# Receptance and gate input projected with the own tokens as weights, and the token ahead of them on VectorE, ScalarE and GpSimd

## The edit

- The panels of `xg` and `r` are loaded in another order of columns (from the same weights), and the projection takes the 64 own tokens as weights and moves 256 or 512 weight columns; the results are copied by ScalarE and turned like the gates.
- The token ahead of the own ones is projected elsewhere: VectorE multiplies the panels of `xg` and of the first half of `r` by that token's feature and adds them up; for the second half of `r` ScalarE scales and GpSimd adds. TensorE sums these accumulators over the partitions (`xg_prev`, `r_prev`), and VectorE puts the results in place. A slot is loaded again only when these engines have used it as well.
- The norm of queries and keys is exp(-0.5 ln x) on ScalarE in place of a square root there and a reciprocal on VectorE.
- Two chunks of the gates run before `g2`, and the numbers of filler units are changed.

```diff
-FILLS |= {"fv0": 3, "fv1": 3, "fv2": 3, "fv3": 3, "o": 4, "nrk": 1}
+FILLS |= {"fv0": 2, "fv1": 2, "fv2": 2, "fv3": 2, "o": 1, "nrk": 1}
 for _l in range(1, LEVELS):
-    FILLS |= {f"{n}_{_l}": 1 for n in ("x0", "x1", "x2", "x3", "z0", "z1", "z2", "z3")}
+    FILLS |= {f"{n}_{_l}": 1 for n in ("x0", "x1", "x2", "x3", "z0", "z2")}
...
+                    if BEFORE[i] in PREV:
+                        n = PREV.index(BEFORE[i]) + 1
+                        if n <= 6:
+                            sp.wait_ge(s["prev_part"], n)
+                        else:
+                            sp.wait_ge(s["prev_scaled"], KW * (n - 6))
...
+            acc = own_last["r1"]
+            for k in range(1, KD):
+                pool.wait_ge(s["prev_scaled"], k + 1)
+                if k > 1:
+                    pool.wait_ge(s["prev_added"], k - 1)
+                pool.tensor_tensor(acc, scaled[0] if k == 1 else acc, scaled[k % 2], ADD).then_inc(s["prev_added"], 1)
...
-            with_last = lambda k: hn[:, k, OWN - 1:S]
-            def shifted_own(names, panels):
-                ...
-                    for k in range(KD):
-                        last = mm(b[:, j % per * (CH + 1):(j % per + 1) * (CH + 1)], w[:, k * P:(k + 1) * P], with_last(k),
-                                  start=k == 0, stop=k == KD - 1)
-                        ...
-                        if k % 4 == 3:
-                            yield
+            def gate_lora_in():
+                b = use("xg_raw0")
+                for k in range(KD):
+                    ...
+                    last = mm(b[halves[k % 2], 0:2 * P], mine(k), two_wide(at.n - 1)[:, k % GW, :, :], start=k < 2,
+                              stop=k >= KD - 2)
+                    ...
+                    if k % 4 == 3:
+                        yield
+            def last_sums(name, accs, n):
+                b = begin(name)
+                pe.wait_ge(s["prev_part"], n)
+                if name == "r_prev":
+                    pe.wait_ge(s["prev_added"], KD - 1)
+                for i, acc in enumerate(accs):
+                    for q in halves:
+                        last = mm(b[q, i:i + 1], acc[:, q], ones[:, 0:1], start=True, stop=True)
...
-            fillers = [shifted_own(["xg"], 2), shifted_own(["r0", "r1"], PAIRS), gate_lora(), narrow("gates", mine),
+            fillers = [gate_lora_in(), narrow("r", mine, turn_before=("xg", 0), turn_last=False),
+                       narrow("gates", mine, turn_before=("r", 1), turn_last=False, chunks=(0, 1)), gate_lora(),
+                       narrow("gates", mine, chunks=range(2, 8)),
...
-            go(aqk, aqk, ACT.Sqrt).then_inc(s["qk_root"], 1)
+            own.link(go(aqk, aqk, ACT.Ln))
+            go(aqk, aqk, ACT.Exp, scale=-0.5).then_inc(s["qk_root"], 1)
...
+            def scale_last(n):
+                for k in range(scales.n, scales.n + n):
+                    ...
+                    if k >= 2:
+                        act.wait_ge(s["prev_added"], max(k - 2, 1))
+                    go(split(scaled[k % 2], 4), four_wide(i)[:, k % KW, :, :], ACT.Copy, scale=hn[:, k, OWN - 1:OWN])\
+                        .then_inc(s["prev_scaled"], 1)
...
+                if j < 4:
+                    scale_last((4, 4, 2, 2)[j])
...
+            def last_token(n):
+                for name, tiles, k in steps[done_steps.n:done_steps.n + n]:
+                    ...
+                    if k:
+                        ins = v_.scalar_tensor_tensor(acc, w, h_k, acc, MUL, ADD)
+                    else:
+                        ins = v_.tensor_scalar(acc, w, h_k, None, MUL)
...
             merge(0, "ma0")
+            last_token(4)
             merge(0, "ma1")
+            last_token(4)
...
+            last_token(6)
             merge(0, "ma2")
+            last_token(6)
             merge(0, "ma3")
             dve.wait_ge(s["qk_root"], 1)
-            link(v_.reciprocal(aqk, aqk))
...
                 dve.sem_inc(work_read(f"mak{g}"), 1)
+                last_token(3)
```

More of the change, by code:

```diff
@@ L67 @@
 ORDER = (["lw", "la"] + ["k"] * 4 + ["w2a2"] + ["k"] * 4 + ["v"] * 8 + ["ak"] * 2 + ["av"] * 2
-         + ["aq"] * 8 + ["xg"] * 2 + ["r"] * 8 + ["g2"] + ["gates"] * 32 + ["att_o"] * 8 + ["rwkv_o"] * 8
+         + ["aq"] * 8 + ["xg"] * 2 + ["r"] * 8 + ["gates"] * 8 + ["g2"] + ["gates"] * 24 + ["att_o"] * 8 + ["rwkv_o"] * 8
          + (["mix"] * 4 + ["xk"]) * 4 + ["xv"] + ["xq"] * 4 + ["xv"] * 3 + ["xo"] * 4 + ["ffn"] * (2 * KF))
@@ L79 @@
 UNIT_AT = (46, 61, 62)
-NARROW = {"aq": (2, KD), "gates": (8, KD), "att_o": (4, 8), "rwkv_o": (4, 8), "mix": (4, KD), "xq": (1, KD), "xo": (4, XH),
+NARROW = {"aq": (2, KD), "xg": (1, KD), "r": (2, KD), "gates": (8, KD), "att_o": (4, 8), "rwkv_o": (4, 8), "mix": (4, KD), "xq": (1, KD), "xo": (4, XH),
           "ffn": (2 * KF // 4, KD), "out": (2, KF)}
@@ L85 @@
 KW = PW // NC
+GW = PW // (2 * P)
 CHUNK0 = {}
@@ L116 @@
 USES = (["lora", "k0", "k1"] + [f"lora2_{p}" for p in range(PAIRS)] + ["k2", "k3", "v0", "v1", "v2", "v3", "akv"]
-        + narrow_uses("aq") + ["xg", "r0", "r1", "g2"] + narrow_uses("gates") + narrow_uses("att_o") + narrow_uses("rwkv_o")
+        + narrow_uses("aq") + ["xg_raw0", "r_raw0", "xg0", "r_raw1", "r0"] + narrow_uses("gates")[:3] + ["g2"]
+        + narrow_uses("gates")[3:] + narrow_uses("att_o") + narrow_uses("rwkv_o")
         + ["mix_raw0", "xk0", "mix_raw1", "mix0", "mix_raw2", "xk1", "mix_raw3", "mix1", "xv0", "xv1"] + narrow_uses("xq")
@@ L125 @@
          + [f"mak{g}" for g in range(4)] + ["rot_q", "rot_k", "v_T"] + [f"fb{j}" for j in range(3)]
-         + ["sc0", "sc1"] + [f"fk{j}" for j in range(3)] + [f"fv{j}" for j in range(4)] + ["pT0", "pT1", "o"])
+         + ["xg_prev", "sc0", "sc1"] + [f"fk{j}" for j in range(3)] + [f"fv{j}" for j in range(4)]
+         + ["r_prev", "pT0", "pT1", "o"])
 for _l in range(1, LEVELS):
@@ L139 @@
     FILLED[_name] = _n
-FILL_EVENTS = [(8, "xg", 0), (24, "r", 0), (24, "xg_act", 0), (40, "r", 1), (44, "g2", 0)]
-_n = 44
+FILL_EVENTS = [(4, "xg_raw", 0), (6, "xg", 0), (12, "r_raw", 0), (20, "r_raw", 1), (22, "r", 0), (32, "xg_act", 0),
+               (40, "g2", 0)]
+_n = 20
 for _name in ("gates", "att_o"):
@@ L147 @@
         FILL_EVENTS.append((_n, _name, _c))
+        if (_name, _c) == ("gates", 1):
+            _n += 4
         if _name == "gates" and _c % 2:
@@ L155, in used_before @@
     n = FILLED[step]
-    return AT_PANEL["xg"][0] + (n // 4 if n <= 44 else 11 + (n - 44) // 2)
+    return AT_PANEL["xg"][0] + (n // 2 if n <= 36 else 18 if n < 40 else 19 + (n - 40) // 2)
 JOINS = [used_before("bonus") + RING + n for n in (1, 2, 3)] + [used_before("w0") + RING + n for n in (4, 5)]
@@ L162 @@
           AT_PANEL["xo"][-1] + 16]
+PREV = AT_PANEL["xg"] + AT_PANEL["r"]
 LATE = len(JOINS)
@@ L228 @@
 xs_shift xs_exp xs_prob xp_out xo_out h3_ready h3_sq h3_sum h3_ms h3_root hn3_ready ffn_silu hid_ready final stored
-w_hi w_lo w_lo_pool quarter_used xhi_ready xlo_ready dve_step act_step""".split()
+w_hi w_lo w_lo_pool quarter_used prev_part prev_moved prev_scaled prev_added xhi_ready xlo_ready dve_step act_step""".split()
 def block_kernel(nc, a, out):
@@ L328, in block_kernel @@
         halves = (slice(0, HD), slice(HD, P))
+        four_wide = lambda i: slot(i).rearrange("p (n k f) -> p k n f", n=4, k=KW)
+        two_wide = lambda i: slot(i).rearrange("p (n k f) -> p k n f", n=2, k=GW)
+        scaled = (flat(nrk), flat(yc))
+        own_last = {"xg": flat(usb)[:, 0:2 * P], "r0": flat(state), "r1": flat(wsb)}
         pcol = lambda name, i=0: par[:, AT[name] + i:AT[name] + i + 1]
@@ L352, in _ @@
                 src = a["panels"][i] if i < SHARED else a["out_panels"][i - SHARED]
-                if i == PANELS - 1:
+                if i in PREV:
+                    n = 2 if i in AT_PANEL["xg"] else 4
+                    g, j = divmod(AT_PANEL["r"].index(i), 4) if n == 4 else (0, AT_PANEL["xg"].index(i))
+                    i0 = AT_PANEL["r"][4 * g] if n == 4 else AT_PANEL["xg"][0]
+                    src = a["panels"][i0:i0 + n][:, :, j * PW // n:(j + 1) * PW // n].rearrange("n p w -> p n w")
+                    sp.dma_start(split(slot(i), n), src).then_inc(panel_full[SLOT[i]], 16)
+                elif i == PANELS - 1:
                     sp.dma_start(slot(i)[:, 0:PW // 2], src[:, 0:PW // 2]).then_inc(s["last_half"], 16)
@@ L447, in turn @@
                 pe.wait_ge(s["raw_out"], n + 1)
-                for i in range(NC // CH):
+                for i in range((2 * P if name == "xg" else NC) // CH):
                     at = (c % 2) * NC // P + i // 2
@@ L452, in turn, with narrow @@
                 last.then_inc(s["turned"], 1)
-            def narrow(name, tokens, ready=None, turn_before=None, turn_last=True):
-                chunks, kd = NARROW[name]
-                for c in range(chunks):
+            def narrow(name, tokens, ready=None, turn_before=None, turn_last=True, chunks=None):
+                kd = NARROW[name][1]
```

(92 more changed lines are left out.)

## The computation

```python
hn = rms_norm(h, norm_mix)
proj = hn @ w_in
q, k, v, p_rwkv, gates = split(proj)
q = rope(rms_norm(q, att_q_norm), positions)        # same for k
# rwkv7_time_mix, of which r and xg are touched:
xs = p_rwkv + mu * (token_shift(p_rwkv) - p_rwkv)   # needs the projection of the token before
r, k, v, xw, xa, xg = split(xs)                     # r: 1024 columns, xg: 256 columns
g = sigmoid(xg) @ g2
# ... wkv7 scan over 256 tokens, layer norm, bonus, y * g
h = h + (sig(g_att) * att_o + sig(g_rwkv) * rwkv_o) @ w_mix_out
# then cross attention over 256 memory tokens, then SwiGLU with 5632 hidden features
```

## The kernel as it stood

| | before |
|---|---|
| time, median of 3 runs | 854.79 us (852.77 to 866.42) |
| profiled execution, its own time | 846.32 us |
| span of its slowest core | 844.2 us (cores 836.6 to 844.2) |
| PE busy | 724.8 us, 86% |
| PE weight loads | 448.3 us, 53% |
| DVE busy | 255.5 us, 30% |
| ACT busy | 166.4 us, 20% |
| POOL busy | 48.8 us, 6% |
| DMA | 250.07 MB, mean 296 GB/s |

### One profiled run, no edit

The page is one execution under the profiler, slowest core; times in us unless marked ns, Lnnn a source line. Parts: engine busy times, 40 slices in busy tenths (PEclk is TensorE's granted clock), DMA queues, the critical chain, the costliest instruction groups (busy, mean ns, idle before and its releaser), DMA issues.

```text
span 844.2 us, 15120 instructions; the slowest of 8 cores (836.6 to 844.2 us)
## 1 busy us (share of the span) xinstructions
PE 724.8 (86%) x6814; PEld 448.3 (53%) x6814; DVE 255.5 (30%) x364; ACT 166.4 (20%) x271; POOL 48.8 (6%) x46
## 2 busy tenths in 40 slices
PE   4998989999999999999999999996766666666665
PEld 3888989779975555664465776432222122122111
DVE  3759677975322332113620242200000000000000
ACT  4374472021321211112200111210000000000000
POOL 0335413000000000000000000000000000000000
PEclk9999999999999999999999999999999999999999
DMA  8944444996578998899999999999999999999995
GB/s 275 340 159 150 160 152 158 290 331 241 181 235 264 314 341 299 281 341 341 342 346 338 334 342 343 344 336 337 338 346 341 330 344 341 346 324 346 344 346 187
DMA packets 34928, 250.07 MB, mean 296 GB/s; under 512 B 3952, under 2 KB 4080, under 8 KB 5040
## 3 DMA queue, kind: packets, MB, share of 16 engines
q1 hardware_dynamic: 34272, 246.14, 86.0%
q0 software_dynamic: 448, 2.88, 1.0%
q10 hardware_dynamic: 144, 0.08, 0.1%
HBM read 248.83 MB, written 0.26 MB: 295 GB/s over the span
## 4 chain that ended last, share of the span: by engine, by line
PE 58%; DMA 33%; DVE 6%; ACT 2%; issue 1%; SPq 0%; POOL 0%; DVEq 0%; ACTq 0%
PE st L467 21%; DMA ring<-in_panels 17%; PE st L439 7%; PE mb L496 7%; PE st L570 5%; DMA vT<-in_panels 4%; DMA ring<-in_out_panels 4%; DMA MTT<-in_panels 4%; DMA vecs<-in_out_panels 4%; PE st L805 3%; PE st L528 2%; PE st L529 2%; PE st L530 2%; PE st L450 2%; DVE wlo L1216 1%; PE mb L646 1%
## 5 line engine op out<-in xcount | busy, mean ns | idle before, releaser
L467 PE MATMUL st<-ring,vecs 128*64 128x512 f32 x336 | 80.5, 604 | 31.4 <-DMA ring<-in_panels 30.9
L528 PE MATMUL st<-xhi,whi 128*128 128x256 f32 x256 | 75.8, 296 | 7.9 <-DVE wlo L1216 5.7
L1541 DVE TENSOR_TENSOR chain<-st,vecs 128x256 f32<-128x256 f32 x11 | 4.7, 425 | 235.7 <-ACT vecs L1162 235.7
L529 PE MATMUL st<-xlo,whi 128*128 128x256 f32 x256 | 73.9, 289 | 0.0
L530 PE MATMUL st<-xhi,wlo 128*128 128x256 f32 x256 | 73.9, 289 | 0.0
L467 PE MATMUL st<-ring,hn 128*64 128x512 f32 x272 | 67.5, 607 | 0.0
L467 PEld LDWEIGHTS st<-ring,vecs 128*64 128x64 f32 x336 | 22.0, 136 | 79.1 <-issue 42.5
L439 PE MATMUL st<-hn,ring 128*128 128x256 f32 (+1 forms) x288 | 52.9, 346 | 11.2 <-DMA ring<-in_panels 11.2
L439 PEld LDWEIGHTS st<-hn,ring 128*128 128x128 f32 x288 | 46.2, 197 | 18.3 <-DMA ring<-in_panels 11.2
L528 PEld LDWEIGHTS st<-xhi,whi 128*128 128x128 f32 x256 | 50.4, 197 | 10.0 <-DVE wlo L1216 6.4
L876 ACT ACTIVATE by_tokens<-st,rs 128x512 f32<-128x512 f32 x23 | 15.8, 687 | 200.5 <-PE st L467 200.5
(11 more groups left out here) (328 smaller groups left out, 949.7 us busy)
## 6 DMA issues: line engine op xcount, KB each, us to landing
ring<-in_panels SPq DMA_DIRECT2D x133, 1024.0 KB, 15.4
vecs<-in_panels SPq DMA_DIRECT2D x25, 1024.0 KB, 25.5
MTT<-in_panels SPq DMA_DIRECT2D x14, 1024.0 KB, 30.8
kT<-in_panels SPq DMA_DIRECT2D x11, 1024.0 KB, 23.1
vT<-in_panels SPq DMA_DIRECT2D x11, 1024.0 KB, 22.0
hn<-in_panels SPq DMA_DIRECT2D x10, 1024.0 KB, 32.8
ring<-in_out_panels SPq DMA_DIRECT2D x7, 1024.0 KB, 34.0
gates<-in_panels SPq DMA_DIRECT2D x6, 1024.0 KB, 33.6
```

The costliest lines, as they stand in the source:

```text
L467: last = mm(b[halves[k % 2], :], tokens(k), w[:, k % KW * NC:(k % KW + 1) * NC], start=k < 2, stop=k >= kd - 2)
L528: mm(dst, w_hi, xhi[:, k, :], start=k == 0, stop=False)
L529: mm(dst, w_hi, xlo[:, k, :], start=False, stop=False)
```

## Forecast, written ahead of the run

TensorE was taken to set the pace before 360 us, the full DMA after. TensorE's 17 us less work, minus 7 us bank waits and 4 us copy wait, left 6 us, taken as 6 to 7: 848 us, range 837 to 858.

## Measured

The kernel needs nearly the same time, 0.44% more.

The changed kernel took 857.39 us (median of 6 runs, 856.62 to 858.69). The ratio to the kernel before is 1.0044, with a 95% interval of 1.0025 to 1.0064: slower by some 3.8 us, which is within 2%. (The bare median of the table before, 854.79 us, would give 2.6 us; the ratio and its interval rest on more runs than that table.) Some executions of either kernel are disturbed by a lower clock on one die and are left out of the comparisons. The range held the time, but the sign was wrong.

What follows compares the result with a forecast made beforehand.

Steps and rivals of the forecast that it cites:

- 17 us less work for TensorE: Receptance and gate-input projection: twenty units less are 20 us, about 3 us given back for turning results and small partition sums.
- 11 us of new waits: TensorE waits: 7 us around the key products and rotation, 4 us for ScalarE's late copy of the second receptance chunk.
- TensorE sets the pace around the change: TensorE busy for all 29.0 us from 175.5 to 204.5 and 38.9 of 40 us from 320 to 360.
- the end follows TensorE's progress before 360 us: DMA is full from 360 us at 341 GB/s; the end comes earlier by what TensorE gains before then.
- The price of a unit: Projection matmuls: 2.0 us per two units in the old form, 1.0 us per unit in the new.
- the twenty units saved: Projection: 40 old units against 16 for receptance and 4 for gate input, worth 20 us of TensorE.
- banks that VectorE reads late: Around key products and rotation, VectorE's added steps precede its reads of work banks TensorE needs: 7 us of TensorE waits.
- the late copy of the second receptance chunk: ScalarE copies it late, sharing 16 steps paced by GpSimd at 1.26 us; TensorE waits 4 us inside the scores.
- 0.75 was reckoned: VectorE's 16 added multiply-adds of 512 columns were priced at 0.75 us each.
- the slower release of the ring's slots costs nothing while the DMA has spare time there: Panel ring around the change: holding slots longer adds 0 us, so the gain stays 6 to 7 us.
- The prediction's own way to a loss: Added steps cost some 0.3 us more each, waits grow to 20 us and delay the softmax, fillers gone: 858 us.
- the named waits: TensorE's waits for VectorE's banks, 7 us, and for ScalarE's copy, 4 us; 20 us in the way to a loss.

## Looking back

### Why the prediction was wrong in sign

The prediction had the changed kernel 6 to 7 us faster: 17 us less work for TensorE, 11 us of new waits, and nothing else.

The main cause: the arithmetic for the token ahead costs more than the projection saves. With that arithmetic left out and TensorE's instructions the same, the kernel took 832.1 us where the kernel before took 844.9 us on the same chip (a single run), a saving of 12.8 us. With it the kernel is 3.8 us slower than before (ratio 1.0044). So the added work gives back some 17 us (12.8 and 3.8). The stage from the first gate-input matmul to the first product with the values of the RWKV part, as a mean over the cores, says the same: 168.2 us before, 154.9 us without the added work, 174.3 us with it.

Point by point:

- That TensorE sets the pace around the change, and that the end follows TensorE's progress before 360 us, held. Leaving the added work out shortened the stage by 13.3 us and the time by 12.8 us.
- TensorE's work was to fall by 17 us; the saving measured is 13 us. The price of a unit was right (2.0 us for two units of the old form, 1.94 us for two of the new), and in the stage TensorE's busy time fell by 15.0 us (167.1 to 152.1 us, means of the cores, with the added work left out), while its idle time rose from 1.0 to 2.8 us. Of the twenty units saved, three had stood behind the last chains. From the first value product to the cross-attention keys both kernels take 81 us (340.9 to 421.4, and 348.9 to 430.0), and TensorE's idle time there grew from 2.9 to 5.7 us, of which, on the core shown, 1.9 us is one wait for the layer norm; so those three brought nothing.
- TensorE was to wait 7 us for banks that VectorE reads late and 4 us for the late copy of the second receptance chunk. These two were nearly right: 5.6 and 4.6 us in the trace of the slowest core, 4.5 and 4.8 us as means of the eight. VectorE's steps of 512 columns took 0.78 us where 0.75 was reckoned, as long as GpSimd was idle.
- The step that failed: "the slower release of the ring's slots costs nothing while the DMA has spare time there". While slots are held the spare time is of no use, as a load needs a free slot. The slots of nine of the ten panels came free with VectorE or ScalarE, the DMA moved 182 GB/s from 204.5 to 240 us, and TensorE waited 2.7 us for gate panels at 247 and 251 us. With all steps kept but slots released by TensorE alone, the kernel took 852.4 us beside 856.4 us on one chip: 4 us.
- Left out of the sum altogether, and the largest of its gaps: the clock. TensorE had been granted 2.4 GHz throughout the stage before (a granted clock of 1.00). Behind the waits for VectorE's banks, for ScalarE's copy and for the first panel it ran at 1.2 GHz for a while (eight matmuls in 3.68 us in place of 1.94 us), about 5.3 us by the rows of one core at either level; behind the two short waits for gate panels it did not. No run isolates this: it goes when the waits go.
- Also left out: GpSimd slows VectorE. A product of 128x256 took 1.49 us beside GpSimd and 0.42 us with ScalarE's and GpSimd's share left out. Moving VectorE's last twelve steps behind its reads, and ScalarE's copy ahead of its steps, removed the waits for banks and for the copy, but let the twelve run beside GpSimd at 1.31 us each and made the kernel 3 us slower (861.0 against 857.6 us), with a 12.2 us wait for a panel.
- The prediction's own way to a loss, with dearer steps, waits grown to 20 us and a late softmax, came to 858 us. That the time fell near it is luck: TensorE waited 0.2 us for the softmax's result, with the added work and without it, and the named waits stayed at 10 us; the loss lay in clock and slots beside them.

From the kernel without the added work to the changed one TensorE runs the same matmuls, and the stage grew by 19.4 us (154.9 to 174.3 us). As means of the eight cores, its idle time in the stage grew from 2.8 to 15.5 us, and its busy time from 152.1 to 158.8 us, at a granted clock of 0.95 to 0.98 in place of 0.99 to 1.00: some 13 us of waits and 7 us of lower clock.

How the 17 us split: left out alone, VectorE's share is worth some 7 us and ScalarE's and GpSimd's 10 us (842.8 and 839.6 us, beside 845.6 us on that chip for all steps kept but slots released by TensorE alone, which on another chip is 4 us below the changed kernel). By another cut, held slots are 4 us, and the order of reads and copy 5 to 7 us once slots are free (846.75 us with the steps moved behind the reads and the slots released by TensorE alone, 6.6 us below the kernel before beside it). Clock and what GpSimd takes from VectorE run through both cuts and were not separated.

### What to carry to other kernels

When work is moved from the busy engine to idle ones, count not their idle time but what waits behind them in program order: every bank they read, every copy they make, every buffer they now hold. If they hold the slots of a ring, a DMA with spare time is no cushion; here moving the work later turned waits for a bank into a wait for a panel. Each wait can also cost clock behind it: here 7 us on top of 13. Leaving the moved work out is the cheapest first experiment, as it gives the saving and the cost apart; and a size read on one chip should be compared only with a kernel run beside it.

### What the runs showed of the hardware

**VectorE and GpSimd.** A product of 128x256 with both operands in SBUF took 1.49 us in the changed kernel, at 219.50 us, while GpSimd was running. With the share of ScalarE and GpSimd left out it reads:

```profile
213.97 0.42 DVE L1480 TENSOR_TENSOR akT<-akT,trig 128x256 f32<-128x256 f32 x1
```

A product of the same size with one operand in a matmul bank (`mb`), at 217.84 us in the changed kernel, took 0.41 us although GpSimd was running. GpSimd's sums of 512 columns took 1.45 us each in the changed kernel. With twelve of VectorE's steps in one block beside them, and the slots released by TensorE alone, twelve sums took 20.0 us, 1.67 us each, and the twelve steps 19.3 us, 1.61 us each. The Trainium skill, "SBUF — State Buffer", section "Who interferes with whom", says that a VectorE instruction with two operands in SBUF contends with a GpSimd instruction that reads SBUF, and one with at most one such operand, outside the two-port modes, does not. The traces agree: 1.49 against 0.42 us, and 0.41 us for the one with a bank.

**Two table loads for a logarithm and its exponential.** ScalarE's timeline in the changed kernel, the logarithm at 190.25 us and the exponential at 192.41 us:

```profile
183.75 1.28 ACT L1073 ACT_TABLE_LOAD   x1
190.25 0.84 ACT L1073 ACTIVATE gates<-gates 128x768 f32<-128x768 f32 x1 [5.22 <-DVE gates L1458]
191.12 1.28 ACT L1074 ACT_TABLE_LOAD   x1
192.41 0.84 ACT L1074 ACTIVATE gates<-gates 128x768 f32<-128x768 f32 x1
```

VectorE's reciprocal, 4.91 us before, is replaced by 0.84 + 1.28 us on ScalarE. The Trainium skill, "ScalarE: Activation LUTs", section "Table sets: the hidden batching unit", has one set that holds both functions, so that one load would serve. Here it was otherwise: each function had its own load, of 1.28 us. The result was ready 9 us before VectorE used it (193.25 to 202.48 us), so VectorE did not wait for the second load.

**Chips differ in the full DMA.** From 600 to 800 us, where the DMA is full, the mean over the cores was 340 GB/s on the chip where the added work was left out, 337 GB/s on the one where the steps were first moved behind the reads, and 338 GB/s on two others. On these chips the kernel before took 844.9 us, 854.3 and 857.6 us, and medians of 853.3 and 852.1 us. That the rate makes the whole of the difference is not shown: 1% of the some 500 us of full streaming would be 5 us, by estimate.
